# Two-layer speech-encoder trunk on eight cores: u evicted by ScalarE, per-head norms laid out by token, position biases made on TensorE, and weight rests moved between softmax steps

**Profile.** How to read it: one execution, slowest core, us unless ns; L and a number is a source line. 1 busy time by engine, 2 the same in 40 slices (tenths; PEclk the granted TensorE clock), 3 DMA queues, 4 the chain that set the end, 5 groups by cost and what they waited for, 6 DMA issues and landing times. The chain is left out here.

```text
span 457.6 us, 7657 instructions; the slowest of 8 cores (450.1 to 457.6 us)
## 1 busy us (share of the span) xinstructions
PE 387.6 (85%) x3003; PEld 350.9 (77%) x3003; DVE 345.2 (75%) x709; ACT 211.1 (46%) x379; POOL 70.0 (15%) x73
## 2 busy tenths in 40 slices
PE   0899994985889998998899959899977978799677
PEld 0899994975889998997876936566876878699367
DVE  7776989599299998658760596999655999867790
ACT  5755412244622202534541536778354455737820
POOL 1000022200330400355620210322000210000000
PEclk9999997897999999999999979999989599979979
DMA  7995459940055110022100050100039457932021
GB/s 200 328 333 178 153 155 192 198 144 1 1 74 123 47 46 2 28 69 90 46 1 1 0 185 0 47 1 3 1 81 293 149 157 238 280 121 94 0 92 47
DMA packets 16852, 48.06 MB, mean 105 GB/s; under 512 B 5504, under 2 KB 6016, under 8 KB 16672
## 3 DMA queue, kind: packets, MB, share of 16 engines
q1 hardware_dynamic: 15472, 43.24, 31.9%
q0 software_dynamic: 768, 2.16, 3.1%
q10 hardware_dynamic: 576, 2.16, 1.4%
HBM read 43.69 MB, written 2.69 MB: 101 GB/s over the span
## 5 line engine op out<-in xcount | busy, mean ns | idle before, releaser
L230 PE MATMUL wide<-x_hi,w_hi_a 128*128 128x352 f32 (+1 forms) x216 | 69.0, 319 | 19.7 <-DVE w_lo_a L216 19.7
L230 PE MATMUL wide<-x_lo,w_hi_a 128*128 128x352 f32 (+1 forms) x216 | 68.0, 315 | 0.0
L230 PE MATMUL wide<-x_hi,w_lo_a 128*128 128x352 f32 (+1 forms) x216 | 68.0, 315 | 0.0
L230 PEld LDWEIGHTS wide<-x_hi,w_hi_a 128*128 128x128 f32 x216 | 42.9, 198 | 20.1 <-issue 13.1
L209 ACT ACTIVATE w_hi_a<-w_raw_a 128x1024 fp32r<-128x1024 f32 x32 | 33.4, 1051 | 31.7 <-PE bank L230 14.3
L1214 DVE RECIPROCAL squares<-squares 128x352 f32<-128x352 f32 (+1 forms) x16 | 34.0, 2123 | 14.6 <-ACT squares L1107 14.6
L230 PEld LDWEIGHTS wide<-x_lo,w_hi_a 128*128 128x128 f32 x216 | 42.9, 199 | 0.0
L230 PEld LDWEIGHTS wide<-x_hi,w_lo_a 128*128 128x128 f32 x216 | 42.8, 198 | 0.0
L216 POOL TENSOR_TENSOR w_lo_a<-w_raw_a,w_hi_a 128x1024 fp32r<-128x1024 f32 x13 | 32.7, 2520 | 61.8 <-ACT w_hi_a L209 61.7
L1018 PE MATMUL wide<-w_hi_a,x_hi 128*128 128x256 f32 (+1 forms) x104 | 29.3, 282 | 4.3 <-PEq L432 2.5
L216 DVE TENSOR_TENSOR w_lo_a<-w_raw_a,w_hi_a 128x1024 fp32r<-128x1024 f32 x19 | 23.6, 1243 | 9.6 <-ACT w_hi_a L209 9.6
(11 more groups left out here) (375 smaller groups left out, 1066.7 us busy)
## 6 DMA issues: line engine op xcount, KB each, us to landing
w_raw_a<-w_even SPq DMA_DIRECT2D x24, 512.0 KB, 4.3
w_raw_b<-w_odd SPq DMA_DIRECT2D x12, 512.0 KB, 5.5
ca<-x_rows SPq DMA_DIRECT2D x8, 512.0 KB, 10.4
w_raw_a<-w_odd SPq DMA_DIRECT2D x6, 512.0 KB, 5.2
w_raw_b<-wo_odd SPq DMA_DIRECT2D x5, 512.0 KB, 4.3
x_ring<-x_cols SPq DMA_DIRECT2D x3, 704.0 KB, 9.7
k_or_s<-x_cols SPq DMA_DIRECT2D x3, 704.0 KB, 13.8
w_raw_a<-wo_even SPq DMA_DIRECT2D x4, 512.0 KB, 7.8
```

What stands on the lines that cost most here:

```text
L230: ins = nc.tensor.matmul(out, w[:, k], x[:, k, cols], start=(k == 0 and n == 0), stop=(k == KD - 1 and n == 2))
```

**Old kernel.**

| what | value |
|---|---|
| median of 3 runs | 461.61 us (461.33 to 462.28) |
| profiled execution | 459.39 us |
| its span, slowest core (7) | 457.6 us |
| spans of the eight cores | 450.1 to 457.6 us, granted clock 0.940 to 0.958 |
| TensorE matmul / weight load busy | 387.6 us (85%) / 350.9 us (77%) |
| VectorE / ScalarE / GpSimd busy | 345.2 (75%) / 211.1 (46%) / 70.0 us (15%) |
| chain that ended last, shares | VectorE 12%, TensorE 9%, DMA 2%, ScalarE 2% of the span |
| DMA | 48.06 MB, mean 105 GB/s |

**Computes.**

```python
# even layer: q,k,v,gate (8 heads of 64) | u, gate of the S5 half (512 wide)
z = _rmsnorm(h, norm_g) @ w_in
q = _rmsnorm(q per head, q_g);  k = _rmsnorm(k per head, k_g)
y_sb  = _stick_breaking(q, k, v) * silu(g_sb)       # strictly causal, cumulative over keys
y     = gelu(_s5_scan(u, ...));  y = y * sigmoid(y @ w_glu + b_glu)
out   = concatenate([y_sb, y * silu(g_ssm)]) @ w_out
# odd layer: 16 query heads, 2 key/value heads
z = _rmsnorm(h, norm_g) @ w_in;  q, k normalised per head
s = q . k * scale - slope[head] * dist              # window of 128 frames + 16 meta tokens
o = softmax with a learned sink(s) @ v;  out = (o * silu(gate)) @ w_out
```

**Patch.**

**Input stage.** `keep_u` moves from VectorE to ScalarE and copies the chunk without the factor; ScalarE sends each tile itself right after its last chunk. VectorE multiplies the reordered u by the inverse root in two operations (`scale_u`) between gate units. For that the inverse root is also needed in the order of the reordered u: each "ms" of TensorE gets three more fp32 matmuls, each step of `invert` three more VectorE operations (`picked`), `keep_factor` one or two more copies. Rests of gs2 and gs3 are taken before the last `turn_inputs`.

**Key stage.** The mean square of a head is taken with the squares as the weights and two columns as the moving operand: per block of 128 tokens an fp32 matmul 128 x 2 (three blocks for a k unit, two for a q unit). Root and reciprocal act on 128 x 6 elements; VectorE copies them out to 128 x 384 (`lay_factors`), TensorE turns them back in two or three transposes ("fs"), and `finish` reads them from PSUM. Rounding and rest of the squares go. TensorE's order is mm(i), ms(i-1), fs(i-2); scores 0 and 1 of the attention stand before the last ms and the last fs. The masks are made in the key stage.

**Loads.** The stage places 2 to 5 and the residual h1 now lie in space that the key stage has done with: after the edge scores SyncE sends eo3, eo4, h1 and eo5 to eo7 and one tile more, all of which it sent at 338.5 us before.

**Odd stage.** eo's product in 24 matmuls of 208 columns instead of 8 of 416 and 8 of 208; VectorE adds once instead of twice; x's hi part is made by ScalarE straight from h1 (scaled by the norm's gain), its lo part by one VectorE operation, and x itself isn't kept. The bias is two matmuls per pair of heads: an identity scaled by the slope (eight of 128 x 128, made by ScalarE) times dist_hi (416 columns, plain distance and distance times the root of 2) and times dist_lo (208). Nine split places. The rests of oo1, oo2, oo3, oo5 and oo7 are spread between `maxima`, `split_probs`, `apply_gates` and `mix_rest`; before, they stood together ahead of `mix_rest(1)` and in `rest_to(oo6)`.

```diff
-NSPLIT = (3, 7)
-SLOTS1 = [0, 1, 2, 3, 4, 5, 6, 0] + [3, 4] + [5, 6, 0, 1, 3, 4] * 3 + [5, 6, 0, 1, 7, 8]
+NSPLIT = (3, 9)
+SLOTS1 = [0, 1, 2, 3, 4, 5, 6, 7] + [3, 4] + [5, 6, 7, 8, 0, 1, 3, 4] * 2 + [5, 6, 7, 8, 0, 1, 9, 10]
...
+            def keep_u(t, c):          # now under ScalarE
+                ring.wait_filled(act, n)
+                if c < NCHUNK - 1:
+                    act.activation(out[:, s0:s0 + CHUNK // TC], z, ACT.Copy).then_inc(ring.emptied["u"], 1)
...
                     for t in range(3 * key[1], 3 * key[1] + 3):
...
+                        last = nc.tensor.matmul(ring.bank(n)[:, o:o + w8], picked[t % 3][0:w].rearrange("p j c -> p (j c)"),
+                                                eights[0:w, 0:w8], start=True, stop=True, skip_group_check=True)
...
-            keep_u(0, 2)
-            keep_u(1, 2)
             rest_tile(m, dve, TILE["gs1"])
-            keep_u(2, 2)
             turn_inputs(0, 2)
-            keep_u(3, 0)
-            keep_u(3, 1)
+            turn_inputs(2, 3)
             rest_tile(m, dve, TILE["gs2"])
-            keep_u(3, 2)
-            turn_inputs(2, 3)
+            rest_tile(m, dve, TILE["gs3"])
             turn_inputs(5, 2)
...
+            def scale_u(part, lo, hi):
+                tt(m.uj[:, lo:hi], m.uj[:, lo:hi], bc(rinv_j, 1, hi - lo), ALU.mult).then_inc(u_scaled, 1)
...
+            if key == ("ms", len(units) - 1):
+                m.early_score(pe, 0)
+            elif key == ("fs", len(units) - 1):
+                m.early_score(pe, 1)
...
-                nc.tensor.matmul(ring.bank(n)[:, 0:w], m.headmean, squares_hi[u % 2][:, 0:w], start=True, stop=False)
-                nc.tensor.matmul(ring.bank(n)[:, 0:w], m.headmean, squares_lo[:, 0:w], start=False,
-                                 stop=True).then_inc(ring.filled, 1)
+                if key[0] == "ms":
+                    for b, lo, hi in blocks(u):
+                        last = nc.tensor.matmul(ring.bank(n)[0:hi - lo, 2 * b:2 * b + 2], squares[u % 2][:, lo:hi],
+                                                m.headmean[:, ::HD].bitcast(F32), start=True, stop=True, skip_group_check=True)
+                else:
+                    for b, lo, hi in blocks(u):
+                        last = nc.tensor.transpose(ring.bank(n)[:, lo:hi],
+                                                   spread[u % 2][0:hi - lo, b].rearrange("p h d -> p (h d)"),
+                                                   m.ident[0:hi - lo, 0:hi - lo])
...
+        def lay_factors(u):
+            dve.reciprocal(r, r).then_inc(inverted, 1)
+            dve.wait_ge(inverted, u + 1)
+            dve.tensor_copy(spread[u % 2][:, 0:nb], bc(r.rearrange("p (b h) -> p b h", h=2), 3, HD)).then_inc(laid_out, 1)
...
         send_tiles(m, sp_, NT0 + NREADY)
+        sp_.wait_ge(e_scored, 1)
+        send_tiles(m, sp_, NT0 + NREADY + 2)
+        sp_.dma_start(m.h1, a["x_query"]).then_inc(m.x_loaded, 16)
+        send_tiles(m, sp_, NT0 + NREADY + NSTAGE[1])
...
-                        nc.tensor.matmul(b[:, 0:2 * NQ].rearrange("p (j n) -> p j n", j=2), whi[:, k], both[:, :, k, :],
-                                         start=(k == 0), stop=False, skip_group_check=True)
-                        last = nc.tensor.matmul(b[:, 0:NQ], wlo[:, k], mhi[:, k, :], start=False, stop=(k == KD - 1),
-                                                skip_group_check=True)
+                        for j, (w, x) in enumerate(((whi, mhi), (whi, mlo), (wlo, mhi))):
+                            last = nc.tensor.matmul(b[:, 0:NQ], w[:, k], x[:, k, :], start=(k == 0 and j == 0),
+                                                    stop=(k == KD - 1 and j == 2))
...
-                    for part in (bias_hi, bias_lo):
-                        nc.tensor.matmul(sc[n % 2][:, BANK * b:BANK * b + 2 * NKEY], ident,
-                                         part[:, h0 + 2 * b:h0 + 2 * b + 2, :].rearrange("p h n -> p (h n)"),
-                                         start=part is bias_hi, stop=part is bias_lo)
+                    slope = slopes[:, h0 // 2 + b, :]
+                    nc.tensor.matmul(sc[n % 2][:, o:o + 2 * NKEY], slope, dist_hi, start=True, stop=True, skip_group_check=True)
+                    nc.tensor.matmul(sc[n % 2][:, o:o + NKEY], slope, dist_lo, start=False, stop=True, skip_group_check=True)
...
+            for e in range(NH1 // 2):
+                act.activation(slopes[:, e, :], m.ident, ACT.Copy, scale=2.0 ** -(e + 1)).then_inc(slopes_ready, 1)
             pair_round(act, "oq", 2)
...
             maxima(2)
+            rest_to(TILE["oo1"])
...
             split_probs(2)
+            rest_to(TILE["oo2"])
...
             split_probs(3)
+            rest_to(TILE["oo3"])
             apply_gates(2)
-            rest_to(TILE["oo6"])
+            rest_to(TILE["oo5"])
             apply_gates(3)
+            mix_rest(1)
             rest_to(TILE["oo7"])
-            mix_rest(1)
```

More of the change, by code:

```diff
@@ L421, in input_stage @@
     for key in order:
-        plan.add(key, {"ms": "roots", "u": "dve", "gs": "dve", "gb": "dve"}.get(key[0], "act"))
+        plan.add(key, {"ms": "roots", "u": "u", "gs": "dve", "gb": "dve"}.get(key[0], "act"))
     ring = m.ring(m.banks, plan)
@@ L469, in _ @@
             send_tiles(m, sp, last_tile + 2)
-            sp.wait_ge(u_moved, 16 * 2 * TC)
+            for part in u_moved:
+                sp.wait_ge(part, 16 * TC)
         @block.gpsimd
@@ L934, in key_stage @@
         order += [("ms", i), ("v", 1, NBLK - first + i)]
+    order += [("fs", i) for i in range(first - 1)]
     for i in range(first, len(units) + 1):
@@ L971, in rounded_after, with blocks @@
         return [i] if (kind == "q" or c == NCHUNK - 1) and i < NT0 else []
+    def blocks(u):
+        w = place(u)[1].stop - place(u)[1].start
+        return [(b, P * b, min(P * b + P, w)) for b in range(-(-w // P))]
     def v_rows(t):
@@ L1208, in keep @@
             tt(dst, ring.bank(n)[:, 0:cols.stop - cols.start], m.rinv[:, cols], ALU.mult).then_inc(ring.emptied["dve"], 1)
-        def finish(u):
-            dst, cols, gain = place(u)
-            r = root[u % 2][:, 0:cols.stop - cols.start]
+        def lay_factors(u):
+            r = root[u % 2][:, 0:2 * len(blocks(u))]
+            if u >= 2:
+                ring.wait_filled(dve, index["fs", u - 2])
+            dve.wait_ge(rooted, u + 1)
             ring.wait_emptied(dve, index["ms", u])
@@ L1233, in vector_part @@
         dve.wait_ge(vc_done, 1)
+        for i in range(2):
+            dve.memset(root[i], 1.0)
         for u in range(first):
             keep(u)
-        for u in range(first):
+        for u in range(first - 1):
+            lay_factors(u)
+        for u in range(first - 1):
             finish(u)
-        keep(first)
-        for u in range(first + 1, len(units)):
+        lay_factors(first - 1)
+        for u in range(first, len(units)):
             keep(u)
@@ L1246, in vector_part @@
                 keep_turned(3)
-            finish(u - 1)
-            if u == YAT + 2:
+            if u > first:
+                lay_factors(u - 1)
+            if u != first + 1:
+                finish(u - 1 if u == first else u - 2)
+            if u == YAT + 1:
                 place_queries()
+        lay_factors(len(units) - 1)
+        finish(len(units) - 2)
         finish(len(units) - 1)
```

319 lines of the change are left out of this document (168 added, 151 removed).

**Effect.** The kernel now needs 2.5% less time.

The changed kernel takes 449.64 us (median of 4 runs, 449.07 to 450.25) where the kernel before took 461.47 in the same comparison; the ratio is 0.9749, 95% interval 0.9718 to 0.9780. The profiled execution took 449.53 us, its span on the slowest core (4) is 447.8. I had forecast 446.0, with 440 to 456. So the direction and the range hold, and 3.6 us of the gain are missing. They aren't missing evenly.

A forecast was written before the change was run, and what follows sets the result against it. The limit was taken to change by stage: TensorE in the key stage and scores, VectorE's chain in the input stage and edge scans. Terms -1.3 - 2.1 - 7.9 - 0.7 - 3.5 = -15.5 gave 446.0 us, range 440 to 456.

The forecast's parts named there:

- Input stage: Start to first v product: -1.3 us, from VectorE losing keep_u and gaining scale_u and picked; bounds -5 and +3.
- Key stage: Up to the first edge scan: -2.1 us, more narrow TensorE work against fewer waits and earlier scores; bounds -7 and +14.
- 9.6 - 5.2 - 2.5: VectorE in the input stage: keep_u's 9.6 us go, scale_u adds 5.2, picked and reductions 2.5; net -1.9.
- late by up to 1.5 us: Input stage: ScalarE's rounds of gs0 to gs2 behind keep_u, each late by this if its idle cover is gone.
- Loads and the odd stage's start: Odd stage's start to first norm: -7.9 us from early loads, cheaper eo tiles and less bias work; bounds -11 and -4.
- the wait of 5.20: Odd stage's start: ScalarE's 5.20 us wait for the first weight tile not loaded ahead was to go.
- the second condition: Odd stage: VectorE's work per eo tile falls to 2.0 to 2.2 us, below TensorE's 2.67, from over 2.9 and biases.
- Scores and end: First norm to output projection: scores -0.7 us, end -3.5 us from spreading the rests ahead of begin_out(0).
- the 0.7 for the shorter bias matmuls: Odd stage's scores: two matmuls of 416 columns per group become two of 208, 0.17 us less in each of four groups.
- narrow instructions don't overlap: Rival 1, input and key stages: 150 narrow fp32 instructions at 0.230 us each, +18.5 us, total 464.5; chance 0.09.
- the loads give the gain back: Rival 2, odd stage: the 19 tiles left arrive late, half of -7.9 and 0.5 go, about 450.5 us; chance 0.12.
- The lock between VectorE and GpSimd: Rival 3, key stage: lay_factors' copy and GpSimd's rests hold one another, +2.6 us, total 448.6; chance 0.06.

**Why the prediction was right, and where it was not.**

The time lies in the range and the sign and most of the size are right, but the sum held together partly by luck: an error of 7.8 us in one step met errors of the other sign that come to 2.9.

**Input stage (-1.3, was +6.5): the step that failed.** It counted VectorE's work off and on, 9.6 - 5.2 - 2.5, and took the balance as the gain. The sizes were fair (scale_u 4.72 in the trace). The use of them was not. The 9.6 stood ahead of the first gate unit, 76.36 before and 76.33 in the changed kernel, where VectorE now waits 2.60 us for the rounds of gs2 and gs3, so taking them off moved nothing; scale_u stands behind it, on the chain, and costs 3.6 of its 4.7 us in the stretch. And I had named two of the causes and priced them at nothing: the rounds behind keep_u ("late by up to 1.5 us") and the load over a DMA at 0.98. What I hadn't done was to follow the late rest of gs2 to its stage place, from there to the load of gb0, and ask what VectorE has queued behind that rest. It was 3.8 us of turn_outputs, and 2.5 us of lateness came through. What the nine `picked` and their matmuls cost by themselves no run shows. My upper bound was +3.

**Key stage (-2.1, was -4.5): the right wait, the narrow work priced too high.** The last product was to come 3.0 us later relative to the stage's start, +7.9 of TensorE's work against 4.94 of its waits. It came 0.5 later. On cores at full clock over the whole stretch, before (core 7) and changed (core 3):

```profile
127.10:264.85 137.75, 131.01 (x1003) 122.45 (x1004) 98.68 (x191) 45.58 (x84) 40.47 (x29) 1.00 0.18 44
132.20:270.60 138.40, 136.43 (x1087) 129.07 (x1087) 77.74 (x214) 37.08 (x83) 27.32 (x14) 1.00 0.19 44
```

The waits fell from 6.7 to 2.0 us, 4.8 less and so nearly as forecast. The work grew by 5.4 and not by 7.9. In this stretch 111 narrow instructions stand in place of 28 at 0.16, so by an estimate from these rows one costs (5.4 + 4.5) / 111 = 0.09 us among the large matmuls, where I had 0.107 from the earlier trace rows. The doubled ones, six more in a row, cost 0.11 each. From the last product to the edge scan the forecast comes to -5.1 (-2.1 - 3.0), measured were -5.5 (16.6 to 11.1). How much of that is the early scores' the run that undoes them shows only roughly: 1.1 over the whole stretch, 2.3 from the last product on.

**Loads and the odd stage's start (-7.9, was -9.1): right size, wrong shares.** The prediction names the wait of 5.20 first. Brought back by itself it costs nothing that is clear of noise, and the bias work 0.3. What carries the stretch is the eo part, 5.9 where the others are undone, and with it VectorE's work per eo tile, which I had in the working (2.0 to 2.2 in place of over 2.9 and the biases) but as the second condition. The eight slopes, 2.0 in the sum, are 1.70 in the trace and stand ahead of the first norm as forecast: spread out they give 1.3 to 1.4 back. The eo pace is 2.68 us per tile as forecast (2.67).

**Scores and end (-4.2, was -3.8).** The rests' part is right by its rows and by the run that undoes it (3.3 in the stretch); the 0.7 for the shorter bias matmuls no run tests. Behind it the last stretch lost 0.5: the two rests that stand behind mix_rest(1) now, which I had given 0.5 in all, make TensorE wait 2.28 us ahead of the last pair.

**The rivals.** That narrow instructions don't overlap is refuted. That the loads give the gain back is refuted for the odd stage's start, but in the input stage, where I had no rival, a load over a full DMA passed a late rest on to VectorE. The lock between VectorE and GpSimd happens, in an operation of which no row of before showed it, VectorE and then GpSimd of the changed kernel:

```profile
197.24 2.06 DVE L1278 COPY head_factors<-head_roots 128x384 f32<-128x384 f32 x1
203.21 0.36 DVE L1278 COPY head_factors<-head_roots 128x384 f32<-128x384 f32 x1
...
211.59 1.65 DVE L1278 COPY head_factors<-head_roots 128x384 f32<-128x384 f32 x1
```

```profile
196.70 2.38 POOL L220 TENSOR_TENSOR w_lo_a<-w_raw,w_hi_a 128x1024 fp32r<-128x1024 f32 x1 [27.90 <-ACT w_hi_a L213]
208.29 4.73 POOL L220 TENSOR_TENSOR w_lo_a<-w_raw,w_hi_a 128x1024 fp32r<-128x1024 f32 x2 [9.21 <-ACT w_hi_a L213]
```

The copy takes 0.36 us alone and 2.06 and 1.65 where it starts inside a rest of GpSimd, and each ends with it (199.30 and 199.08; 213.24 and 213.02). That is what the Trainium skill says in "SBUF — State Buffer", section "Who interferes with whom", and the trace agrees. TensorE has no wait for this copy in the trace, and on this core it meets a rest in two of sixteen units, so no cost is to be seen; no run measures it.

**What to carry to other kernels.**

Before pricing work that is taken off an engine, find the next wait on that engine: work that ends in a wait is worth nothing, and work added behind it costs itself. A wait for a late load is cheap if ready work stands ahead of it and dear if it stands behind; another order of the same instructions was worth 4.3 us of its stretch here, and 3.9 with the input stage of before. Where several parts relieve the same pair of engines, test them together as well as alone: here two of three cost next to nothing to undo, and all three 8.4 us of the stretch and 6 of the time. Before calling a us in a stretch an effect, compare cores with the same granted clock.

**What the runs showed of the hardware.**

Narrow fp32 passes (128 x 2 columns, each with its own 128 x 128 weights) start 0.11 us apart in the changed kernel's trace (0.03 for the first two of a group, 0.09 after blocks of fewer tokens), near what six alike did in the earlier trace rows, and last 0.25; 76 more of them cost 8.3 us of the stretch. A hold between VectorE and GpSimd catches a copy with one SBUF operand (2.06 us against 0.36) as it does an operation with two. A 512 KB weight load that is issued while the DMA is at 1.02 took 10.45 us (71.13 to 81.58), where the median of the even layer's tiles is 4.4. And the granted clock differs between cores of one execution at the same place of the program, with means of 1.00, 0.83 and 0.66 over the odd stage's first 10 us, and its stretch to the first norm takes 31.7, 33.3 and 34.6 us with them.
